# A decoder layer on one core: routing ranked in three parts, a shorter slot chain, and low-rank products in turns

## The chip, the core and the metric
The kernel runs on one core of a Trainium2 chip. The metric is device time in microseconds (us), the median of three executions. Everything is float32. The granted TensorE clock is given as a share of 2.4 GHz: 1.00 is 2.4 GHz, 0.50 is 1.2 GHz.

## The reference
One layer on x of 1024 tokens by 1024 columns:
```python
proj = x @ w_in                                # 3200 columns, four head groups
y_sb = stick_breaking_attention(q, k, v)       # 4 heads of 64
y_da = diff_attention(...)                     # 4 heads, two maps of 32 each
y_sc = b_gate * conv3(c_gate * h)
# RWKV-7: tokens mixed with their predecessor, then three low-rank products
log_decay = -exp(-0.5) * sigmoid(w0 + tanh(xw) @ w_up)   # rank 32
a = sigmoid(a0 + xa @ a_up)                              # rank 32
g = sigmoid(xg) @ g_up                                   # rank 64
y_rw = (recurrence(...) + bonus) * g
x = layer_norm(ALPHA * x + concat(...) @ w_out)
# mixture of experts, 16 experts in 4 groups of 4
affinity = sigmoid(x @ router_w); select = affinity + router_b
best_group = argmax(sum of the two largest select in each group)
idx = top 2 of select inside best_group; gate = affinity[idx] / sum
out = sum over e of combine[:, e] * (silu(x @ w_gate[e]) * (x @ w_up[e])) @ w_down[e]
x = layer_norm(ALPHA * x + out)
```

## The kernel before
Tokens lie in NT = 8 tiles of 128. Each engine runs its own list of instructions and waits on counting semaphores S[...]. On VectorE `link(ins)` makes an instruction increment `vchain` and waits for it at once.

**Projection into groups.** TensorE turns x and then makes NFILL = 50 fills `fill(n)`, each eight products into one PSUM bank (bank 4 + n % 4), lines L1411 and L1416; ScalarE evacuates them (`evac`, L734, L740). After fill 18 TensorE makes the twelve low-rank products `aux(0)` to `aux(11)` (L1426): a // 4 selects decay, rate or gate, that is rows 0 to 31, 32 to 63 or 64 to 127 of the same operand, and a % 4 the half of the channels and of the tokens. They go through banks 0 to 3 in that order, ScalarE evacuates all twelve (L759 with exp, L761 as copy), and product a waits for eviction a - 4. VectorE waits for the four decay evictions and goes on with the sigmoid (L971, L972), scans and, later, the convolution (from L1030), which follows GpSimd's product L672, which follows fill 25. TensorE asks for results of this chain again after fill 29 and after fill 36.

**Planned stage.** The recurrence, both attentions, the output projection and the routing products stand in an order that `make_plan` computes. It holds lanes of steps with a cost in us and dependencies. It takes, again and again, the candidate with the earliest start, which is the later of its engine's free time and each dependency's end plus HOP = 0.4; ties go by a rank. Each engine then issues its steps in that order. Tile i of the output projection is `pj`, in two column halves of four parts; VectorE adds the residual (`sum`, L1203) and takes the statistics (`st`, L1171 to L1175); ScalarE computes 1/sd and the normalised tile (`nm`, L830 to L837); VectorE multiplies by the gain (`gn`, L1165); GpSimd adds the bias (`bs`, L686); TensorE turns the tile (`ro`, L1386, eight products into banks 4 and 5); ScalarE copies it (`rc`, L885); TensorE multiplies it by the router (`rm`, L1645); ScalarE takes exp(-logit) (`re`, L890). In the planner's own clock the end of this stage is: sum(7, 1) 476.84 to 477.49, re(6) 477.53 to 477.73, st(7) 477.89 to 479.49, nm(7) from 479.89, gn(7) from 482.29; earlier, re(3) ends at 465.19, gn(6) at 466.12, and sum(7, 0) starts at 467.60.

**Routing.** When all eight tiles are through `re`, VectorE ranks them together (L1238 to L1266): affinity, group scores, ranks by pairwise tests, the selection `rk`. TensorE counts it (L1656, L1658). VectorE makes slot numbers, gates and, per token, place and block (L1278 to L1317), then the one-hot tiles (L1319 to L1321), which TensorE multiplies (L1662) to get the token of each slot. VectorE sets `ids_ready` (L1332). GpSimd gathers the rows of each block of 128 slots (L693), and the experts run block by block: `gather_turn` (turns, bank 0 and 1), `xg_copy` on ScalarE (L901), `up` (L1685), `gate_exp` (L906), `gated` on VectorE (L1340 to L1346), `turn_h`, `down` (L1708). SP loads expert weights five ahead; after `ids_ready` it waits for the two first gathers, then issues `load_down(4, 4)`, whose destination lies over the routing tiles. The first blocks are issued so:
```python
# TensorE                      # ScalarE
gather_turn(0)                 # xg_copy(0)
gather_turn(1)                 # xg_copy(1)
up(0)                          # gate_exp(0)
```


## Time and profile before
| | us |
|---|---|
| median of 3 runs (1253.85 to 1259.67) | 1256.6 |
| profiled execution | 1258.1 |
| its span | 1256.1 |
| TensorE busy | 1073.2 (85%) |
| VectorE busy | 614.1 (49%) |
| ScalarE busy | 381.7 (30%) |

The span is what the profiler saw of that execution; 2.0 us lie around it. Busy shares are averages over stages with different limits, and a stage has to be read by itself. In the chain of waits, TensorE holds 66% of the span, VectorE 22%, DMA 5%. The mean granted clock is 0.927.

### The profile page before, as it was taken

To read this page: it belongs to the slowest core of one execution; us is meant where nothing else is said; L and a number is where in the kernel's file an instruction comes from. 1 tells how busy PE (TensorE), PEld (TensorE's weight loads), DVE (VectorE), ACT (ScalarE), POOL (GpSimd) and SP (SyncE) were. 2 spreads that over 40 slices of the span, in tenths; PEclk is the share of its full clock that TensorE was granted. 3 is DMA by queue.
4 is the path that set the end of the run, shared out by engine and by line. 5 is a ranking of instruction groups with operands and counts; after the bars stand their busy time and mean duration, and the time that the engine had idled before them with its cause. 6 is when DMAs were issued, how large, how long until landed. Compare 5 with 4: busy or idle time off the path is not lost.

```text
span 1256.1 us, 18555 instructions
## 1 busy us (share of the span) xinstructions
PE 1073.2 (85%) x7700; PEld 596.6 (47%) x7700; DVE 614.1 (49%) x1035; ACT 381.7 (30%) x728; POOL 119.9 (10%) x91
## 2 busy tenths in 40 slices
PE   7999999999998988888998999996289999976400
PEld 4444444444445777666774445564244444432100
DVE  2131493460004978688797678522622232222197
ACT  0000220210003665565465465532021221211042
POOL 0021000100001000010100001010010000000174
PEclk9999979999999999899998999997589999988755
DMA  7281101001100000000007100054449998699262
GB/s 240 83 312 47 34 17 35 16 0 34 50 1 2 3 2 3 2 3 2 3 3 287 65 17 18 34 218 150 181 163 368 346 357 325 243 372 370 98 232 110
DMA packets 54439, 152.21 MB, mean 121 GB/s; under 512 B 8108, under 2 KB 32973, under 8 KB 47693
## 3 DMA queue, kind: packets, MB, share of 16 engines
q1 hardware_dynamic: 49164, 132.05, 28.5%
q0 software_dynamic: 5184, 18.88, 4.1%
q8 instruction: 67, 1.10, 0.4%
q14 instruction: 24, 0.19, 0.0%
HBM read 123.91 MB, written 27.00 MB: 120 GB/s over the span
## 4 chain that ended last, share of the span: by engine, by line
PE 66%; DVE 22%; DMA 5%; ACT 3%; issue 2%; SPq 1%; POOL 0%; POOLq 0%; DVEq 0%; ACTq 0%
PE pb L1416 23%; PE pb L1685 10%; PE pb L1626 8%; PE pb L1492 6%; PE pb L1411 4%; PE pb L1386 3%; DVE arena L1133 3%; DVE mixT L1342 2%; PE pz L1565 2%; PE pz L1386 2%; DVE arena L1375 2%; DMA mid<-in_moe_w_in 2%; DVE arena L1129 1%; PE pz L1549 1%; PE pb L1594 1%
## 5 line engine op out<-in xcount | busy, mean ns | idle before, releaser
L1416 PE MATMUL pb<-arena 128*128 128x512 f32 x672 | 291.9, 596 | 1.8 <-DVE arena L978 1.8
L1416 PEld LDWEIGHTS pb<-arena 128*128 128x128 f32 x672 | 127.9, 191 | 162.7 <-issue 161.6
L1492 PE MATMUL pb<-arena 64*64 64x64 f32 x2944 | 111.5, 226 | 14.8 <-DVE arena L1090 5.5
L1626 PE MATMUL pb<-mid,mixT 128*128 128x512 f32 x256 | 120.5, 606 | 1.3 <-DMA mid<-in_w_out 1.3
L1492 PEld LDWEIGHTS pb<-arena 64*64 64x64 f32 x2944 | 99.3, 139 | 34.7 <-issue 10.4
L1340 DVE TENSOR_SCALAR mixT<-mixT 128x256 f32<-128x256 f32 x20 | 5.9, 294 | 195.2 <-ACT mixT L906 195.2
L1685 PE MATMUL pb<-mid,mixT 128*128 128x512 f32 (+1 forms) x160 | 67.4, 636 | 13.4 <-DMA mid<-in_moe_w_in 6.7
L740 ACT ACTIVATE mid<-pb 128x512 f32<-128x512 f32 x26 | 15.5, 597 | 185.2 <-PE pb L1416 185.2
L1386 PE MATMUL pb<-cst,arena 128*128 128x128 f32 x352 | 60.5, 288 | 9.6 <-POOL arena L686 6.7
L1626 PEld LDWEIGHTS pb<-mid,mixT 128*128 128x128 f32 x256 | 46.2, 194 | 46.4 <-issue 45.7
L807 ACT ACTIVATE arena<-pb 128x512 f32<-128x512 f32 (+3 forms) x96 | 46.4, 483 | 55.2 <-PE pb L1386 55.0
L1386 PEld LDWEIGHTS pb<-cst,arena 128*128 128x128 f32 x352 | 40.5, 143 | 32.3 <-issue 15.8
L1411 PE MATMUL pb<-arena 128*128 128x512 f32 x128 | 55.3, 592 | 0.0
L798 ACT ACTIVATE arena<-pz,stat 128x128 f32<-128x128 f32 (+7 forms) x64 | 47.0, 739 | 21.6 <-DVE stat L1148 21.3
L906 ACT ACTIVATE mixT<-pb 128x256 f32<-128x256 f32 x20 | 7.7, 383 | 141.4 <-PE pb L1685 141.4
L1148 DVE TENSOR_REDUCE stat<-pz 128x1 f32<-128x128 f32 (+7 forms) x64 | 48.5, 758 | 2.2
L1685 PEld LDWEIGHTS pb<-mid,mixT 128*128 128x128 f32 (+1 forms) x160 | 25.4, 179 | 44.4 <-issue 44.4
L1133 DVE TENSOR_TENSOR_SCAN arena<-cst,arena 128x128 f32<-128x128 f32 (+7 forms) x32 | 44.2, 1380 | 0.2
L679 POOL TENSOR_TENSOR arena<-arena,cst 128x256 f32<-128x256 f32 x8 | 7.7, 965 | 375.4 <-DVE arena L1086 375.4
L1162 DVE MEMSET mid<- 128x128 f32 x1 | 0.2, 165 | 88.6 <-PE pb L1416 88.6
L1565 PE MATMUL pz<-qk 32*128 32x512 f32 (+3 forms) x192 | 40.2, 529 | 2.5 <-DVE arena L1136 1.2
L1685 PE MATMUL pb<-vt,mixT 128*128 128x512 f32 (+1 forms) x80 | 39.0, 646 | 3.1 <-DMA arena<-in_moe_w_in 3.1
(242 smaller groups left out, 1596.6 us busy)
## 6 DMA issues: line engine op xcount, KB each, us to landing
mid<-in_moe_w_in SPq DMA_DIRECT2D x10, 2048.0 KB, 12.6
arena<-in_w_in SPq DMA_DIRECT2D x21, 512.0 KB, 3.9
vt<-in_moe_w_in SPq DMA_DIRECT2D x5, 2048.0 KB, 12.2
arena<-in_moe_w_in SPq DMA_DIRECT2D x5, 2048.0 KB, 12.3
mid<-in_moe_w_down SPq DMA_DIRECT2D x10, 1024.0 KB, 9.6
y_d<-mixT SPq DMA_DIRECT2D x20, 512.0 KB, 6.5
arena<-in_moe_w_down SPq DMA_DIRECT2D x9, 1024.0 KB, 7.1
qk<-in_moe_w_in SPq DMA_DIRECT2D x8, 1024.0 KB, 12.3
```

The lines of the kernel that those rows point to most:

```text
L798: A((bufS, bufE)[m][p][:, 0:n], da_logits(it, m), ACT.Exp, bias=stat[:, 16 + 4 * p + m:17 + 4 * p + m], accum_out=stat[:, 18 + 4 * p + m:1 ...
L807: A(bufT[p][:, k0:k1, :], bank[4][:, 0:(k1 - k0) * P].rearrange("p (k t) -> p k t", t=P), ACT.Copy).then_inc(S["at_wT"], 1)
L1133: link(V.tensor_tensor_scan(bufE[p][:, rev], cst[:, ONES, 0:1].to_broadcast([P, n]), bufS[p][:, rev], 0.0, ALU.mult, ALU.add))
L1148: V.tensor_reduce(stat[:, 16 + 4 * p + m:17 + 4 * p + m], z, AX.X, ALU.max, negate=True).then_inc(S["da_max"], 1)
L1342: V.reciprocal(e, e).then_inc(S["gate_step"], 1)
L1386: return nc.tensor.transpose(o, i, C(IDENT))
L1411: last = MM(o, xT[:, k, t * P:(t + 1) * P], wv[:, k, :], start=k == 0, stop=k == KD - 1)
L1416: last = MM(o, wring[:, t % 4, k, :], xT[:, k, half * 512:(half + 1) * 512], start=k == 0, stop=k == KD - 1)
L1492: mm = MM(o[hs, q, :], lhs, rhs, start=first, stop=final)
L1565: last = MM(da_logits(it, m)[:, c:e], qk[lo:lo + 32, 4 + j, i * P:(i + 1) * P], qk[lo:lo + 32, 6 + j, c:e], start=True, stop=True)
L1626: last = MM(bank[6 + c], mixT[:, k, i * P:(i + 1) * P], wout[k][:, c * 512:(c + 1) * 512], start=n == 0, stop=n == 7)
L1685: last = MM(bank[4 + b % 2][rows, :], xgT[b % 2][:, k, rows], up_rows(load, k), start=k == 0, stop=k == KD - 1)
```

## The change
- Low-rank products (`low_rank`): four turns, each the decay, rate and gate product of one quarter, into banks 0, 1, 2 or 4, 5, 3. ScalarE evacuates decay and rate, VectorE copies the gate product. From the third turn on TensorE waits for the evictions of two turns before; VectorE's sigmoid waits for seven of ScalarE's evictions.
- The normalisation of tile 7: ScalarE computes only 1/sd; VectorE applies mean, 1/sd, gain and bias in two column halves (`scalar_tensor_tensor`, two per half). Turns, copies and the router product of tile 7 wait half by half. GpSimd takes no part.
- Ranking: a function `route_select(lo, hi)` for tiles 0 to 3, 4 to 6 and 7. The first two are planner steps `rs` on VectorE, cost 5.5, due after re(3) and re(6), with the last rank in ties. The best group comes from maxima and an ordering constant. Instructions of two chains alternate, each waiting by `need` for its own predecessor only (`mark` counts without waiting).
- Slots: constants are prepared earlier, two chains alternate, the block comes from rounding by adding and subtracting a large constant, and the gates are computed after `ids_ready`; SP waits for them ahead of `load_down(4, 4)`.
- `up(0)` is issued ahead of `gather_turn(1)` on TensorE. ScalarE's order stays.

```diff
...
+EARLY = [(0, 4), (4, NT - 1)]
...
-        add("act", ("nm", i), 2.0, ("st", i))
-        add("dve", ("gn", i), 1.15, ("nm", i))
-        add("pool", ("bs", i), 2.4, ("gn", i))
-        add("pe", ("ro", i), 0.9, ("bs", i), ("dr", NT - 1), ("rc", i - 1) if i else None)
+        last = i == NT - 1
+        add("act", ("nm", i), 0.6 if last else 2.0, ("st", i))
+        add("dve", ("gn", i), 2.9 if last else 1.15, ("nm", i))
+        if not last:
+            add("pool", ("bs", i), 2.4, ("gn", i))
+        add("pe", ("ro", i), 0.9, ("gn" if last else "bs", i), ("dr", NT - 1), ("rc", i - 1) if i else None)
         add("act", ("rc", i), 1.3, ("ro", i), ("rm", i - 1) if i else None)
...
+    for n, (lo, hi) in enumerate(EARLY):
+        add("dve", ("rs", n), 5.5, ("re", hi - 1))
...
+    sp.wait_ge(S["gates_done"], 1)
...
-            for a in range(12):
-                what, j, half = a // 4, a // 2 % 2, a % 2
...
+            for q in range(4):
+                j, half = q // 2, q % 2
+                for what in range(2):
+                    act.wait_ge(S["low_done"], 3 * q + what + 1)
...
+                    A(dst, low_bank(what, q), ACT.Exp, bias=stat[:, 2 * what + j:2 * what + j + 1], scale=-1.0).then_inc(S["aux_evac"], 1)
...
+        elif step == "nm" and which[0] == NT - 1:
...
+            A(rstd, var, ACT.Ln, bias=small[:, 34:35]).then_inc(S["achain"], 1)
+            links[0] += 1
+            act.wait_ge(S["achain"], links[0])
+            A(rstd, rstd, ACT.Exp, scale=-0.5).then_inc(S["ln_norm"], 1)
...
+            a = A(x1T[:, 0:4, :], bank[4].rearrange("p (k t) -> p k t", t=P), ACT.Copy)
+            if last:
+                a.then_inc(S["x1_half_tev"], 1)
+                act.wait_ge(S["x1_t"], NT)
+            A(x1T[:, 4:8, :], bank[5].rearrange("p (k t) -> p k t", t=P), ACT.Copy).then_inc(S["x1_tev"], 1)
...
-    v.wait_ge(S["aux_evac"], 4)
+    for q in range(4):
+        v.wait_ge(S["low_done"], 3 * q + 3)
+        V.tensor_copy(M67[:, q // 2, q % 2 * 512:(q % 2 + 1) * 512], low_bank(2, q)).then_inc(S["gate_copied"], 1)
+    v.wait_ge(S["aux_evac"], 7)
...
+    def route_select(lo, hi):
...
+        v.wait_ge(S["rl_ev"], hi)
+        need(mark(TS(rl[:, tiles_], rl[:, tiles_], 1.0, None, ALU.add)))
+        need(mark(V.reciprocal(a, rl[:, tiles_])))
+        need(mark(TT(sel[:, tiles_], a, rbias[:, :].unsqueeze(1).to_broadcast([P, n, NE]), ALU.add)))
+        TT(t[0], s4[:, :, 0], s4[:, :, 1], ALU.max)
...
+        g_at = mark(TT(t[3], s4[:, :, 2], s4[:, :, 3], ALU.min))
+        for d, c in enumerate(cmps, 1):
+            last = TT(c, s4[:, :, 0:EPG - d], s4[:, :, d:EPG], ALU.is_ge)
+        r_at = mark(last)
...
+        need(g_at)
+        TT(g, t[0], t[2], ALU.max)
+        TT(t[4], t[0], t[2], ALU.min)
+        g_at = mark(TT(t[5], t[1], t[3], ALU.max))
+        r_at = add_rank(1)
+        need(g_at)
+        g_at = mark(TT(t[4], t[4], t[5], ALU.max))
+        r_at = take_rank(1)
+        need(g_at)
+        g_at = mark(TT(g, g, t[4], ALU.add))
+        r_at = add_rank(2)
+        need(g_at)
+        g_at = mark(V.tensor_reduce(top, g4, AX.X, ALU.max))
+        r_at = take_rank(2)
+        need(g_at)
...
+        need(g_at)
+        g_at = mark(V.tensor_reduce(top, g4, AX.X, ALU.max))
+        need(r_at)
+        r_at = mark(TS(rank, rank, 2.0, None, ALU.is_lt))
+        need(g_at)
+        g_at = mark(TT(order, order, top.unsqueeze(2).to_broadcast([P, n, EPG]), ALU.is_equal))
+        need(g_at)
+        TT(rank, rank, gfirst[:, groups].unsqueeze(2).to_broadcast([P, EPG * n, EPG]), ALU.mult).then_inc(S["route_sel"], 1)
...
+                _, _, minus, rstd = fin_stat(NT - 1)
+                v.wait_ge(S["ln_norm"], NT)
+                for c in range(2):
+                    h_ = slice(c * 512, (c + 1) * 512)
+                    part = x1[:, NT - 1, h_]
+                    link(STT(part, part, minus, gb[:, 0, h_], ALU.add, ALU.mult))
+                    last = STT(part, part, rstd, gb[:, 1, h_], ALU.mult, ALU.add)
+                    if c == 0:
+                        last.then_inc(S["x1_half"], 1)
+                        v.wait_ge(S["x1_ready"], NT - 1)
+                last.then_inc(S["x1_ready"], 1)
+        elif step == "rs":
+            route_select(*EARLY[which[0]])
...
+    route_select(NT - 1, NT)
...
-    link(TT(starts, ends, nb, ALU.subtract))
...
-    link(TT(pos, pos, bank[0][:, 0:NT * NE].rearrange("p (i e) -> p i e", i=NT), ALU.add))
-    link(STT(tmp, pos, float(P), starts.unsqueeze(1).to_broadcast([P, NT, NE]), ALU.is_ge, ALU.mult))
-    link(TT(pos, pos, first.unsqueeze(1).to_broadcast([P, NT, NE]), ALU.add))
-    link(TT(pos, pos, tmp, ALU.add))
-    link(TT(pos, pos, rk, ALU.mult))
...
-    link(V.tensor_reduce(lo, pos, AX.X, ALU.add))
-    link(TT(lo, lo, hi, ALU.subtract))
+    need(u_at)
+    m_at = mark(TT(more, counts.unsqueeze(2).to_broadcast([P, NE, NH // 2]), small[:, 56:56 + NH // 2].unsqueeze(1).to_broadcast([P, NE, NH // 2]), ALU.is_gt))
+    p_at = mark(TT(pos, upto.rearrange("p (e i) -> p i e", e=NE), tot.rearrange("p (e i) -> p i e", e=NE), ALU.subtract))
+    need(m_at)
+    m_at = mark(V.tensor_reduce(nb, more, AX.X, ALU.add))
+    need(p_at)
+    p_at = mark(TT(pos, pos, bank[0][:, 0:NT * NE].rearrange("p (i e) -> p i e", i=NT), ALU.add))
+    need(m_at)
+    m_at = mark(V.tensor_tensor_scan(ends, cst[:, ONES, 0:NE], nb, 0.0, ALU.mult, ALU.add))
+    need(p_at)
+    p_at = mark(TT(base, pos, first.unsqueeze(1).to_broadcast([P, NT, NE]), ALU.add))
+    need(m_at)
+    m_at = mark(TT(starts, ends, nb, ALU.subtract))
+    need(m_at)
+    need(mark(STT(starts, starts, float(CH), shift, ALU.mult, ALU.add)))
+    need(mark(STT(tmp, pos, float(P), starts.unsqueeze(1).to_broadcast([P, NT, NE]), ALU.is_ge, ALU.mult)))
+    need(mark(TT(pos, base, tmp, ALU.add)))
...
+    h_at = mark(V.tensor_reduce(hi, pos, AX.X, ALU.max))
+    need(mark(V.tensor_reduce(lo, pos, AX.X, ALU.add)))
+    need(mark(TT(lo, lo, hi, ALU.subtract)))
+    need(mark(TS(slotf, both, -1.0, None, ALU.add)))
...
-        link(V.tensor_reduce(gates[:, s, :], tmp, AX.X, ALU.add))
-        link(TT(gates[:, s, :], gates[:, s, :], den, ALU.mult))
...
-    link(V.tensor_reduce(blk, starts_before, AX.X, ALU.add))
-    link(TS(blk, blk, -1.0, None, ALU.add))
-    link(STT(place, blk, -float(P), both, ALU.mult, ALU.add))
-    link(V.tensor_copy(tokf, tok[:, :]))
+    b_at = mark(TS(blk, slotf, 1.0 / P, -0.5 + 0.5 / P, ALU.mult, ALU.add))
+    V.tensor_copy(slots.rearrange("p s i -> p (s i)"), slotf)
+    need(b_at)
+    need(mark(TS(blk, blk, 12582912.0, None, ALU.add)))
+    need(mark(TS(blk, blk, -12582912.0, None, ALU.add)))
+    need(mark(STT(place, blk, -float(P), slotf, ALU.mult, ALU.add)))
...
+    need(mark(TT(cmb, aff, rk, ALU.mult)))
+    d_at = mark(V.tensor_reduce(den, cmb, AX.X, ALU.add))
+    for s, w in enumerate((hi, lo)):
+        need(mark(TT(tmp, pos, w.unsqueeze(2).to_broadcast([P, NT, NE]), ALU.is_equal)))
+        need(mark(TT(tmp, tmp, cmb, ALU.mult)))
+        need(mark(V.tensor_reduce(gates[:, s, :], tmp, AX.X, ALU.add)))
+    need(mark(V.reciprocal(den, den)))
+    for s in range(2):
+        last = TT(gates[:, s, :], gates[:, s, :], den, ALU.mult)
+    last.then_inc(S["gates_done"], 1)
...
+    def low_rank(q):
+        j, half = q // 2, q % 2
+        if q >= 2:
+            pe.wait_ge(S["aux_evac"], 2 * q - 2)
+            pe.wait_ge(S["gate_copied"], q - 1)
+        for what, (lo, hi) in enumerate(((0, 32), (32, 64), (64, 128))):
+            MM(low_bank(what, q), low_up[lo:hi, j * P:(j + 1) * P], rw[lo:hi, 6, 1 + half * 512:1 + (half + 1) * 512], start=True, stop=True).then_inc(S["low_done"], 1)
...
             pe.wait_ge(S["bias_evac"], 4)
-            for a in range(12):
-                aux(a)
+            pe.wait_ge(S["fill_evac"], 18)
+            for q in range(4):
+                low_rank(q)
+        if n == 19:
+            pe.wait_ge(S["aux_evac"], 8)
+            pe.wait_ge(S["gate_copied"], 4)
...
             pe.wait_ge(S["x1_tev"], i)
-        for k in range(KD):
-            last = turn(bank[4 + k // 4][:, (k % 4) * P:(k % 4 + 1) * P], x1[:, i, k * P:(k + 1) * P])
+        for c in range(2):
+            if last_tile and c == 1:
+                pe.wait_ge(S["x1_ready"], NT)
+            for k in range(4 * c, 4 * c + 4):
...
             pe.wait_ge(S["rl_ev"], i)
         for k in range(KD):
+            if i == NT - 1 and k == 4:
+                pe.wait_ge(S["x1_tev"], NT)
             last = MM(bank[0][:, 0:NE], x1T[:, k, :], rwr[:, k, :], start=k == 0, stop=k == KD - 1)
         last.then_inc(S["rl_done"], 1)
...
     gather_turn(0)
+    up(0)
     gather_turn(1)
-    up(0)
...
```

## Rows read from the trace of the kernel before

**Rows 1.** Chain of waits: start us, us, engine, what is written, line, count
```profile
784.82 1.92 PE pz L1565 x8
...
867.25 2.35 POOL arena L686
...
872.79 3.61 PE pz L1645 x16
897.73 7.05 PE pz L1662 x32
...
913.31 1.94 PE pz L1386 x8
915.25 9.00 PE pb L1685 x16
```

**Rows 2.** VectorE in order of time: start us, us, line, operation, [idle before]
```profile
223.87 0.75 DVE L1030 TENSOR_SCALAR mixT<-mid,conv 128x1024 f32<-128x1024 f32 x1 [25.37 <-POOL mid L672]
...
861.31 0.69 DVE L1203 SCALAR_TENSOR_TENSOR arena<-arena,pb 128x512 f32<-128x512 f32 x1 [11.40 <-PE pb L1626]
...
863.60 0.15 DVE L1175 TENSOR_SCALAR stat<-stat 128x1 f32<-128x1 f32 x1
...
876.63 0.23 DVE L1238 TENSOR_SCALAR arena<-arena 128x128 f32<-128x128 f32 x1 [8.88 <-ACT arena L890]
876.90 0.95 DVE L1239 RECIPROCAL arena<-arena 128x128 f32<-128x128 f32 x1
...
881.87 0.35 DVE L1256 TENSOR_TENSOR mixT<-arena 128x24 f32<-128x24 f32 x3
...
883.11 0.17 DVE L1259 TENSOR_TENSOR arena<-arena,mixT 128x8 f32<-128x8 f32 x1
883.32 0.17 DVE L1260 TENSOR_TENSOR arena<-arena,mixT 128x8 f32<-128x8 f32 x1
...
884.01 0.29 DVE L1266 TENSOR_TENSOR arena<-arena 128x128 f32<-128x128 f32 x1
...
884.98 0.20 DVE L1271 RECIPROCAL arena<-arena 128x8 f32<-128x8 f32 x1
885.68 0.42 DVE L1278 TENSOR_TENSOR_SCAN mixT<-mixT,pz 128x128 f32<-128x128 f32 x1 [0.50 <-PE pz L1658]
...
895.66 1.23 DVE L1319 TENSOR_TENSOR mixT<-cst,arena 128x1024 f32<-128x1024 f32 x1
```

**Rows 3.** ScalarE in order of time around the last tile, same columns
```profile
846.58 0.18 ACT L890 ACTIVATE arena<-pz 128x16 f32<-128x16 f32 x1 [2.03 <-PE pz L1645]
...
863.00 0.18 ACT L890 ACTIVATE arena<-pz 128x16 f32<-128x16 f32 x1 [2.33 <-PE pz L1645]
...
871.65 1.08 ACT L885 ACTIVATE mid<-pb 128x512 f32<-128x512 f32 x2 [5.74 <-PE pb L1386]
```

**Rows 4.** TensorE in order of time: low-rank products, then a turn of an expert
```profile
154.22 14.31 PE L1426 MATMUL pz<-mid,low_up 32*128 32x512 f32 x24
...
928.09 1.06 PE L1386 MATMUL pz<-cst,mixT 128*128 128x128 f32 x8
```

**Rows 5.** Stretches of the low-rank stage: busy by engine, granted clock, DMA share, GB/s
```profile
154.20:158.20 4.00, 4.00 (x14) 2.25 (x14) 0.00 (x0) 2.90 (x5) 0.00 (x0) 1.00 0.00 0
158.20:168.50 10.30, 10.30 (x13) 3.16 (x11) 9.79 (x2) 4.71 (x8) 0.00 (x0) 0.50 0.00 0
168.50:171.90 3.40, 3.40 (x5) 1.48 (x5) 3.40 (x1) 0.60 (x1) 0.00 (x0) 0.50 0.00 0
```

**Rows 6.** TensorE's weight loads in the low-rank stage, in order of time
```profile
156.05 0.61 PEld L1426 LDWEIGHTS pz<-mid,low_up 32*128 32x128 f32 x4 [0.24 <-issue]
...
159.51 0.33 PEld L1426 LDWEIGHTS pz<-mid,low_up 32*128 32x128 f32 x1 [0.52 <-issue]
161.34 0.50 PEld L1426 LDWEIGHTS pz<-mid,low_up 64*128 64x128 f32 x2 [1.50 <-ACT mixT L759]
...
168.47 0.50 PEld L1416 LDWEIGHTS pb<-arena 128*128 128x128 f32 x2 [1.50 <-issue]
```

More of the change, by code:

```diff
@@ L1279, in _ @@
[L1279 removed]
+            first = small[:, 40:56]
+            u_at = mark(V.tensor_tensor_scan(upto, go_on, tot, 0.0, ALU.mult, ALU.add))
             counts = upto[:, NT - 1:NT * NE:NT]
[L1281 to L1282 removed]
```

175 lines of the change are left out of this document (85 added, 90 removed).

## The prediction
> **What bounds the kernel now.** I read the page first (busy shares, slices, chain shares), then the chain of waits from 850 us on, then each engine in order of time through the same stretch. Until 861.3 us TensorE sets the pace. Then the last tile goes through a serial stretch: normalisation on ScalarE, the bias on GpSimd, transposes, router, 7.7 us of ranking on VectorE, counting, 10 us of slot arithmetic, one-hot tiles, 32 products of 7.05 us, gather, first expert [rows 1, 2]. From 915 us TensorE again sets the pace, so a microsecond taken out of this stretch should arrive at the end. The second place is the low-rank stage at 154 us: TensorE is occupied for all of it, and nothing later in the projection waits for anything but TensorE. VectorE idles 25.37 us before the convolution at 223.87 [rows 2], which itself follows TensorE's fills. So what is gained or lost on TensorE there also arrives.
>
> **1. Tile 7's normalisation in halves.** The sum is taken against times of the trace. The statistics end at 863.75 (863.60 + 0.15). Before: ScalarE's pass over the tile, VectorE's gain, GpSimd's bias 867.25 + 2.35 = 869.60, eight transposes at the low clock (1.94 us, the same operation as in [rows 1]), copies 1.09, router 3.61 [rows 1, 3]; VectorE's ranking starts at 876.63 [rows 2]. After: four VectorE passes over 512 columns replace them. The trace has that operation on 512 columns at 0.69 us, reading PSUM [rows 2]; with a link of 0.03 a half takes 1.41 us, both 2.82.
> But VectorE isn't free at 863.75. The order is written by the planner, whose candidate with the earliest start goes first, in the planner's own costs. There step st(7) starts at 477.89 and ends at 479.49; re(6) ends at 477.73, so with the hop of 0.4 rs(1), the ranking of tiles 4 to 6, is ready at 478.13: after st(7) has started, before it ends. It starts at 479.49. gn(7) is ready only at 479.49 + 0.4 + 0.6 + 0.4 = 480.89. So rs(1) stands between st(7) and gn(7), on the path. On the chip re(6) is done at 863.18 [rows 3], so it doesn't wait, it just occupies VectorE. Its length (48 columns, 12 groups): eight memsets 0.33; +1, reciprocal, bias 0.22 + 0.48 + 0.23 (the reciprocal between the 0.95 of 128 columns and the 0.20 of 8 [rows 2]); four group maxima and minima and three pair tests 0.65; then ten rounds of two alternating chains. A dependent small operation follows after 0.21 us (883.11 to 883.32), while three independent ones need 0.35 together [rows 2], so a round of one operation of each chain costs about 0.21: 2.1. Sum 4.0 us, to 867.75.
> gn(7) then delivers its first half at 869.2 and the second at 870.6. Transposes of the first half 869.2 to 870.2, of the second to 871.6, its copy (half of 1.09) to 872.2; the router's first four tiles 871.7 to 873.5, the other four to 875.3, exp and semaphores 0.3: the ranking of tile 7 can start at 875.7 instead of 876.6. **Gain 0.9** (bounds: 0 to 4.5, the upper if rs(1) lay elsewhere).
> rs(0) stands after gn(6), waits for re(3), done at 846.76 [rows 3], and takes 4.2 us; the sum of tile 7's first half moves from about 849 to 851. Nobody needs it before 861.3. Cost nothing; if it were twice as long, still nothing.
>
> **2. Ranking of tile 7 alone.** Before, 876.63 to 884.30: 7.67 us [rows 2]. After: memsets lie in the wait; +1 0.22, reciprocal of 16 columns 0.28, bias 0.21, seven independent operations 0.56, ten rounds 2.1: 3.4. **Gain 4.3** (bounds 2 to 5). The count products (1.22 us) and their semaphore stay.
>
> **3. Slots.** Before, 885.68 to 895.66: 9.98 us until the first one-hot tile [rows 2]. After, the critical chain is: scan 0.45, more 0.42, its reduction 0.45 (behind the position subtraction), scan 0.22, subtract 0.25, combine 0.21, four 128-column links of 0.32 (0.29 of the row at 884.01 and 0.03 [rows 2]), with the second reduction 0.52, then seven small ones at 0.21. That is 0.45+0.42+0.45+0.22+0.25+0.21+1.28+0.52+1.47 = 5.3; say 5.0, since the rest overlaps. **Gain 5.0** (bounds 4 to 5.5). The gates, now behind ids_ready, take about 3.2 us beside the gather: from the end of the one-hot products, 897.73 + 7.05 = 904.8, to the second turn at 913.31 [rows 1] nobody asks for them. SP's new wait, with the load of the fifth expert's down weights and all later loads queued behind it, stands behind SP's wait for both gathers, which ends later; without that cover it would cost those 3.2 us in the loads alone. The one-hot products (7.05 us) stay.
> The Trainium skill (VectorE: DVE Perf Modes, The DRAIN you can't avoid) states that the next operation doesn't start until the pipe is empty, and that leaving out semaphores between chained ones gains nothing. By that the two chains of a ranking would not hide each other; the trace disagrees, with 0.35 us for three independent operations [rows 2]. Its price is a rival below.
>
> **4. up(0) ahead of gather_turn(1).** Removes from the front of up(0) the second turn, 1.94 us [rows 1]. But ScalarE's order is unchanged: xg_copy(0), xg_copy(1), gate_exp(0). The first gate's exp now waits for the second turn (1.06 us at the high clock [rows 4]) and its copies (1.09) plus two semaphores, 2.25. That is +0.3. Besides, up(0) ran at the low clock for its first 4 us and took 9.00 us; the turn no longer runs at the low clock, matmuls do in its place, which costs up to 1.0 more if the clock rises at the same distance from the gather. **Loss 0.6** (bounds -0.8 to +1.3).
>
> **5. Low-rank products in turns.** Twelve products of two passes each, 14.3 us [rows 4]. 13 passes ran in the first 4.0 us at granted clock 1.00 (2.4 GHz; the 14th of the row is the last fill's), the rest at 0.50 (1.2 GHz), and the clock came back only at 171.9, 3.4 us into the next fill [rows 5]; so 10.3 us of stage and 3.4 of fill are at half speed. At the low clock a pass of one row part follows its predecessor after 0.33 + 0.52 = 0.85 us [rows 6], so at the high one after 0.43. Neighbouring parts of 32 rows overlap: the loads at 156.05 (four within 0.61 us) run ahead [rows 6], and the attention's logits put eight passes into 1.92 us [rows 1], 0.24 each. Now the third product of each turn has 64 rows. When the trace goes from 32 to 64 rows, at 161.34, the load waits 1.50 us, like the one at 168.47 that goes to 128 rows, against 0.52 without a change of form [rows 6], though rows 64 to 127 were idle and its eviction was long done. So the form change lets the array run empty. A turn is then: two 32-row products overlapped, until 1.4 us; the 64-row one 0.93 more: 2.3 us, four turns 9.3 at the high clock. In the first 4.0 us that makes 10 passes, fewer than the 13 of before. Nothing says that the clock stays up with less in flight; I let it fall at the same point, and the remaining 5.3 us become 10.3. Stage 14.3: **gain 0** (bounds: loss 1.7, one more stretch of 3.4 us at half speed; gain 10.2, rival A). The evictions split over ScalarE and VectorE are faster than these products, and VectorE's sigmoid moves later by less than the stage is long, 14.3, inside the 25.37 us idle.
> The Trainium skill (TensorEngine Tiling (Array Packing), Key Properties) says that changing the tiling mode, not just the tile, drains the engine; the 1.50 us of 161.34 agrees. Without a drain the sum would be 10.2 us larger.
>
> **Sum.** 0.9 + 4.3 + 5.0 - 0.6 + 0 = 9.6 us. Against the profiled execution: span 1256.1 to 1246.5, time 1258.1 to 1248.5. That execution is 1.5 above the median, so the median goes from 1256.6 to **1247.0**.
>
> **Rivals.**
> A. The three row parts do overlap. Then a product costs 0.43 us as in the logits row, twelve 5.2 plus 0.6 of waits for evictions: 5.8 instead of 14.3, and with three parts in flight the clock may stay up, which saves the fill's 1.7 (half of 3.4) too: 10.2. Time 1236.8. For it the load at 156.05, against it the one at 161.34 [rows 6]. The Trainium skill (TensorE: Matmul & The Clock Gate, Why this matters for your kernels, on small-K matmuls) promises this concurrency for distinct row groups. Chance 0.12.
> B. The array drains, but the clock doesn't fall, or for one stretch only: 14.3 to 9.3 and the 1.7, so 6.7 at most. Time 1240.3. Chance 0.1; against it, the clock stayed at 0.50 up to 168.5 although 64-row passes ran without a gap [rows 5].
> C. No overlap of chains on VectorE: 28 operations a ranking at 0.21 make 5.9, not 3.4, rs(1) 2.3 more, slots 0.8: 5.6 of the gain go. Time 1252.6, within 0.5%. Chance 0.08.
> D. Slower: the clock. The order of products up to 861 us is fixed, but after a shifted projection the low-clock stretches fall elsewhere among attention and recurrence. One stretch of 3.4 us costs 1.7; to be slower by 0.5% it would take ten more than now (17 us). Time 1263. Nothing in the trace speaks for so many. Chance 0.02.
>
> **Chances.** Forecast 0.68, its own range 1243.5 to 1250. Faster by over 0.5% (6.3 us, about what a measurement of this kernel can tell from no change; the three runs spread 5.8) holds for A, B and most of the forecast: 0.88. Within 0.5%: C and the forecast's upper tail, 0.1. Slower 0.02. Range 1236 to 1251.5: A and B inside, C left out.
>
> **What would show it.** VectorE: a ranking of 3.9 us between the statistics and the gain of tile 7; 3.4 us from the last router exp to the count products; 5.0 from the scan to the first one-hot. TensorE: L1426's successor still some 14 us later, the clock at 0.50 from about 158, and a load that waits at each 32/64 change. The first expert's exp some 20.1 us after the last one-hot product, where its products ended after 924.25 - 904.78 = 19.5 [rows 1]. Wrong if rs(1) isn't on the path, if the low-rank stage takes under 8 us, or if the gates or the SP queue's new wait hold the weights back.

## The result, and the profile after

| | before | after |
|---|---|---|
| median, us (lowest to highest, 4 runs each) | 1255.3 (1253.9 to 1259.7) | 1234.1 (1232.1 to 1236.2) |
| ratio, 95% interval | | 0.9844 (0.9816 to 0.9872) |
| profiled execution, us | 1258.1 | 1236.2 |
| its span, us | 1256.1 | 1234.2 |

The ratio is 1.6% less time, 19.6 us (16.1 to 23.1). Forecast were 1247.0 us and 9.6 us less, and 1234.1 lies 1.9 us under the low end of the range. It is about twice the forecast gain, and that surplus is what has to be explained. (The forecast set out from 1256.6, the median of three executions; with a fourth it is 1255.3. The ratios here and below aren't quotients of the medians beside them, so a difference taken from each can be 1 to 3 us apart.)

The page of the kernel after: span, busy share of TensorE and VectorE, and the granted clock in 40 slices.
```profile
span 1234.2 us, 18625 instructions
...
PE 1062.5 (86%) x7700; PEld 589.7 (48%) x7700; DVE 620.3 (50%) x1106; ACT 377.6 (31%) x722; POOL 117.5 (10%) x90
...
PEclk9999999999999999899998999998599999989755
```
TensorE issues the same 7700 products and is busy 10.7 us less. No product was taken away, so its busy time can have changed through the clock and through overlap alone.

TensorE in order of time through the low-rank stage, after (start us, us, line, operation, count):
```profile
152.33 2.18 PE L1514 MATMUL pz<-mid,low_up 32*128 32x512 f32 x6
154.44 1.13 PE L1514 MATMUL pb<-mid,low_up 32*128 32x512 f32 x4
155.50 3.23 PE L1514 MATMUL pz<-mid,low_up 64*128 64x512 f32 x8
158.66 1.13 PE L1514 MATMUL pb<-mid,low_up 32*128 32x512 f32 x4
159.72 1.12 PE L1514 MATMUL pz<-mid,low_up 64*128 64x512 f32 x2
160.78 14.43 PE L1505 MATMUL pb<-arena 128*128 128x512 f32 x33
```
The fill after the stage starts at 160.78: the stage takes 8.45 us, where it took 14.25 (154.22 to 168.47, [rows 4, 6]). A product stands in these rows as two passes, and a 32-row pass is one of the decay or rate products, which use 32 rows of the array. A group of four 32-row passes (decay and rate, two passes each) starts 1.06 us before the 64-row pair that follows it (154.44 to 155.50), and the pair starts 1.06 before the next group, so a turn is 2.11 us.

Stretches of the same stage, after (busy us by engine, then granted clock, DMA share, GB/s):
```profile
152.30:156.30 4.00, 4.00 (x13) 1.19 (x12) 0.69 (x1) 2.56 (x5) 0.00 (x0) 1.00 0.00 0
156.30:160.80 4.50, 4.50 (x14) 1.21 (x13) 1.38 (x2) 2.80 (x5) 0.00 (x0) 1.00 0.00 0
160.80:165.00 4.20, 4.20 (x11) 1.98 (x11) 4.08 (x3) 0.29 (x1) 0.00 (x0) 1.00 0.00 0
```
The clock is 1.00 (2.4 GHz) in all three, where [rows 5] had 0.50 (1.2 GHz) for 10.3 us of stage and 3.4 us of fill.

TensorE's weight loads there, after (in brackets the idle time before):
```profile
153.38 0.29 PEld L1514 LDWEIGHTS pz<-mid,low_up 64*128 64x128 f32 x2 [0.76 <-issue]
154.44 0.30 PEld L1514 LDWEIGHTS pb<-mid,low_up 32*128 32x128 f32 x4 [0.76 <-issue]
...
161.31 0.19 PEld L1505 LDWEIGHTS pb<-arena 128*128 128x128 f32 x1 [0.24 <-issue]
```
A load that changes the form waits 0.76 us and one that doesn't waits 0.24. These are the 1.50 and 0.52 of [rows 6] at twice the clock. So the array does run empty at each change between 32 and 64 rows, as forecast. The Trainium skill (TensorEngine Tiling (Array Packing), Key Properties) says that a change of the tiling mode drains the engine; the 0.76 us agrees.

VectorE in order of time around the last tile, after:
```profile
852.50 0.69 DVE L1313 SCALAR_TENSOR_TENSOR arena<-arena,pb 128x512 f32<-128x512 f32 x1 [8.66 <-PE pb L1721]
...
854.79 0.15 DVE L1201 TENSOR_SCALAR stat<-stat 128x1 f32<-128x1 f32 x1
...
855.11 0.19 DVE L1239 TENSOR_SCALAR arena<-arena 128x48 f32<-128x48 f32 x1
...
858.71 0.74 DVE L1329 SCALAR_TENSOR_TENSOR arena<-arena,stat,qk 128x512 f32<-128x512 f32 x1
...
866.41 0.17 DVE L1239 TENSOR_SCALAR arena<-arena 128x16 f32<-128x16 f32 x1 [4.17 <-ACT arena L913]
...
869.36 0.17 DVE L1285 TENSOR_TENSOR arena<-arena 128x16 f32<-128x16 f32 x1
870.91 0.42 DVE L1360 TENSOR_TENSOR_SCAN mixT<-mixT,pz 128x128 f32<-128x128 f32 x1 [1.39 <-PE pz L1767]
...
875.93 1.22 DVE L1397 TENSOR_TENSOR mixT<-cst,arena 128x1024 f32<-128x1024 f32 x1
...
888.05 0.24 DVE L1420 TENSOR_TENSOR gates<-gates,arena 128x8 f32<-128x8 f32 x2
```
Row by row: the ranking of tiles 4 to 6 stands between the statistics and the gain of tile 7 (854.90 with its first memset, to 858.71). The ranking of tile 7 runs from 866.41 to 869.53. From the scan to the first one-hot tile it is 5.02 us. The gates end at 888.29, before the gather has landed.

TensorE in order of time from the one-hot products to the second expert, and two ScalarE rows between them, after:
```profile
878.01 7.03 PE L1771 MATMUL pz<-mixT 128*128 128x32 f32 x32 [7.20 <-DVE mixT L1399]
890.40 1.97 PE L1475 MATMUL pz<-cst,mixT 128*128 128x128 f32 x8 [5.35 <-DMA mixT<-x_d,slot_tok]
893.54 8.93 PE L1794 MATMUL pb<-vt,mixT 128*128 128x512 f32 x16 [1.18 <-ACT mixT L924]
902.31 1.04 PE L1475 MATMUL pz<-cst,mixT 128*128 128x128 f32 x8
907.83 0.70 PE L1475 MATMUL pb<-cst,mixT 128*128 128x128 f32 x2 [4.48 <-DVE mixT L1435]
908.33 1.91 PE L1475 MATMUL pz<-cst,mixT 128*128 128x128 f32 x8
...
903.39 1.09 ACT L924 ACTIVATE mixT<-pz 128x512 f32<-128x512 f32 x2 [9.89 <-PE pz L1475]
904.36 0.39 ACT L929 ACTIVATE mixT<-pb 128x256 f32<-128x256 f32 x1
```
The second turn now follows `up(0)`; the gate's exp (904.36) waits behind the copies of that turn (903.39). TensorE then stands idle for 4.48 us, and the turn at 908.33 takes 1.91 instead of the 1.06 of [rows 4].

Granted clock around that idle time, after, same columns as above:
```profile
903.00:907.40 4.40, 0.35 (x4) 0.16 (x2) 2.51 (x4) 1.36 (x3) 0.94 (x1) 1.00 0.89 313
907.40:911.00 3.60, 3.17 (x12) 2.67 (x13) 0.38 (x1) 1.10 (x3) 0.48 (x1) 0.53 0.84 348
```
The clock is at 1.00 while TensorE stands idle and at its low level when it resumes.

**Where the 21.9 us of the two profiled executions lie.** Each line is the length of a stretch before and after, from the rows named or shown above. The last two lines also use the start of the second expert's reciprocal on VectorE (936.80 before, 918.26 after) and the end of VectorE's last pass over the output (1250.43 and 1228.56).

| stretch | before | after | gain | forecast |
|---|---|---|---|---|
| start to the first low-rank product | 154.22 | 152.33 | 1.9 | 0 |
| low-rank stage | 14.25 | 8.45 | 5.8 | 0 |
| from there to the last sum of tile 7 | 692.84 | 691.72 | 1.1 | 0 |
| to the ranking that ends last | 15.32 | 13.91 | 1.4 | 0.9 |
| to the scan | 9.05 | 4.50 | 4.6 | 4.3 |
| to the first one-hot tile | 9.98 | 5.02 | 5.0 | 5.0 |
| to the second expert's reciprocal | 41.14 | 42.33 | -1.2 | -0.6 |
| to the end | 313.63 | 310.30 | 3.3 | 0 |

Routing up to the one-hot tile gave 10.9 for 10.2 forecast. The low-rank stage, forecast at nothing, is the largest single term. The third line holds what the fill behind that stage gains by running at the high clock, 1.7 us; so the low-rank part makes 7.5 of the 21.9, and 0.6 went lost elsewhere in those 692 us, where no run says. The first line is not the change's: TensorE's code ahead of fill 18 is the same in all kernels of this study, and thirteen profiles of changed kernels have the first low-rank product between 152.33 and 152.93, the one of before at 154.22. It fits that this profiled execution (1258.1) was 2.8 us above the median of 1255.3. In the last line, the waits of TensorE for expert weights are part of it: 16.5 us in all before, 14.2 after; the other 1.0 isn't traced.

### The profile page after: what moved, and what is told of

Its sections match the earlier page's. It is cut to its first block, busy times and chain, and to the rows that moved or that the text cites. A ratio compares the mean times of both kernels' runs of the same rounds, so it can differ in the third digit from the quotient of the medians.

```text
span 1234.2 us, 18625 instructions
## 1 busy us (share of the span) xinstructions
PE 1062.5 (86%) x7700; PEld 589.7 (48%) x7700; DVE 620.3 (50%) x1106; ACT 377.6 (31%) x722; POOL 117.5 (10%) x90
## 4 chain that ended last, share of the span: by engine, by line
PE 66%; DVE 22%; DMA 5%; ACT 3%; issue 2%; SPq 1%; POOL 0%; POOLq 0%; DVEq 0%; ACTq 0%
PE pb L1505 23%; PE pb L1794 11%; PE pb L1721 9%; PE pb L1587 6%; PE pb L1500 4%; PE pb L1475 3%; DVE arena L1159 3%; DVE mixT L1431 2%; PE pz L1660 2%; DVE arena L1464 2%; PE pz L1475 2%; DVE arena L1155 1%; DMA mid<-in_moe_w_in 1%; PE pz L1644 1%; PE pb L1689 1%
## 5 line engine op out<-in xcount | busy, mean ns | idle before, releaser
L1587 PEld LDWEIGHTS pb<-arena 64*64 64x64 f32 x2944 | 97.9, 138 | 35.8 <-issue 10.3
L807 ACT ACTIVATE arena<-pz,stat 128x128 f32<-128x128 f32 (+7 forms) x64 | 47.0, 739 | 21.3 <-DVE stat L1174 21.0
```

What stands on the lines that cost most here:

```text
L807: A((bufS, bufE)[m][p][:, 0:n], da_logits(it, m), ACT.Exp, bias=stat[:, 16 + 4 * p + m:17 + 4 * p + m], accum_out=stat[:, 18 + 4 * p + m:1 ...
L1587: mm = MM(o[hs, q, :], lhs, rhs, start=first, stop=final)
```

## Experiments

All kernels compute the whole layer. The ratio is to the kernel before on the same chip, with its 95% interval; "us" is the median. Three groups of four ran with before at 1255.7, 1255.9 and 1255.8.

| kernel | us | ratio | stage, us | clock in it |
|---|---|---|---|---|
| low-rank part alone | 1246.0 | 0.9942 (0.9922 to 0.9961) | 8.45 | 1.00 |
| routing alone | 1244.1 | 0.9928 (0.9904 to 0.9953) | 12.7 | falls |
| gate product between | 1239.7 | 0.9892 (0.9862 to 0.9922) | 9.49 | 1.00 |
| all products in one form | 1237.0 | 0.9870 (0.9844 to 0.9896) | 7.07 | 1.00 |
| the whole change again | 1236.2 | 0.9848 (0.9823 to 0.9873) | 8.45 | 1.00 |
| ranking behind the gain | 1233.2 | 0.9821 (0.9797 to 0.9845) | as whole | 1.00 |
| gate's exp first | 1232.3 | 0.9821 (0.9795 to 0.9846) | as whole | 1.00 |
| turn first | 1236.2 | 0.9843 (0.9818 to 0.9868) | as whole | 1.00 |
| each part alone | 1248.2 | 0.9942 (0.9921 to 0.9964) | 18.8 | falls |
| old order on 64 rows | 1238.7 | 0.9864 (0.9831 to 0.9897) | 9.0 | 1.00 |
| no interleaving | 1241.2 | 0.9882 (0.9848 to 0.9916) | as whole | 1.00 |
| both moves | 1231.8 | 0.9806 (0.9783 to 0.9829) | as whole | 1.00 |

### The two halves of the change
Low-rank part alone: the products, evictions and waits of the turns on the routing of before.
```diff
-                    for a in range(12):
-                        aux(a)
+                    for q in range(4):
+                        low_rank(q)
```


> The kernel before with the low-rank change alone (turns, banks, evictions); routing, tile 7's normalisation and the expert order as before. Theory 1 (the array runs empty at each change between 32 and 64 rows, and the clock stays at 1.00 because two parts are worked on at once): stage 8.5 us instead of 14.3, the next fill at full clock, 7.5 us faster than the kernel before. Theory 2 (the clock's fall was a matter of alignment, and the order does little): 0 to 3 us faster on average, and the fall is seen in this kernel too.


Routing alone: everything else, with the old low-rank order.
```diff
-                    for q in range(4):
-                        low_rank(q)
+                    for a in range(12):
+                        aux(a)
```


> The whole change without the low-rank part. By the stretches of the two traces the routing stretch gives 10.9 us, the first two experts lose 1.2, so 9 to 11 us faster than before; with the theory that the 2 us shorter wait for weights near the end belongs to the change, up to 13. The low-rank stage must show 14.3 us and a clock at 0.50 from some 4 us after its start, as before, if the order is the cause (theory 1); at 1.00 in this run, alignment is (theory 2).


By the ratios the low-rank part is worth 7.3 us (5 to 10) and routing 9.0 (6 to 12). That is 16.3 together, against 19.6 and 19.1 for the whole; the intervals take that in. By the medians they are 9.7 and 11.6, 21.3 together. The forecast had 0 for the first and 9.6 for the second. So routing came out near the forecast by either, and the step that failed is the low-rank one. With the old order the clock falls again:

Stretches of the stage, routing alone:
```profile
152.50:156.50 4.00, 4.00 (x14) 1.89 (x12) 0.00 (x0) 2.66 (x4) 0.00 (x0) 1.00 0.00 0
156.50:160.00 3.50, 3.50 (x8) 1.55 (x7) 2.59 (x2) 3.00 (x5) 0.00 (x0) 0.78 0.00 0
160.00:164.00 4.00, 4.00 (x6) 1.53 (x5) 4.00 (x1) 1.20 (x2) 0.00 (x0) 0.50 0.00 0
```
A mean of 0.78 between 1.00 and 0.50 puts the fall 1.5 us before 160.0, so at 158.5, 5.5 us into the stage; in [rows 5] it came 4.0 us into it.

### Which order holds the clock
The gate product between the two others, so that decay and rate of one turn are apart:
```diff
-                for what, (lo, hi) in enumerate(((0, 32), (32, 64), (64, 128))):
+                for what, lo, hi in ((0, 0, 32), (2, 64, 128), (1, 32, 64)):
```


> The whole change with the order decay, gate, rate inside a turn, so that the 64-row product stands between the two 32-row ones: every product is alone and every one is followed by a change of form. Theory 1: a turn costs 3 x 1.05 = 3.2 us, stage 12.7 at full clock, and with less in flight the clock falls, which makes it about 17: 4 to 11 us slower than the whole change. If the array did not run empty at a change of form, three products would overlap more evenly and nothing is lost. If only the clock's alignment counts: exactly 4.2 us slower, clock at 1.00.


All products on 64 rows, by weights padded with zero rows, in the same order:
```diff
-                for what, (lo, hi) in enumerate(((0, 32), (32, 64), (64, 128))):
-                    MM(low_bank(what, q), low_up[lo:hi, j * P:(j + 1) * P],
+                for what, weights, lo, hi in ((0, low_z[:, 0, :], 0, 64), (2, low_up[64:128, :], 64, 128), (1, low_z[:, 1, :], 0, 64)):
+                    MM(low_bank(what, q), weights[:, j * P:(j + 1) * P],
```


> The whole change with decay and rate weights padded by zero rows to 64 rows, order decay, gate, rate: every product of the stage has 64 rows, so no change of form. If the change of form is what costs: no load waits 0.76 us inside the stage, a turn costs 1.72 us (four passes on rows 0 to 63, the gate beside them), stage 7.3 us instead of 8.45, 1.1 us faster than the whole change. If it isn't: the two products that shared the array now follow one another, same 2.1 us a turn or more, and no gain.


The first missed. TensorE in order of time, gate product between:
```profile
154.70 0.69 PE L1514 MATMUL pb<-mid,low_up 32*128 32x512 f32 x1
155.22 0.59 PE L1514 MATMUL pz<-mid,low_up 32*128 32x512 f32 x1
155.23 0.59 PE L1514 MATMUL pb<-mid,low_up 32*128 32x512 f32 x1
155.75 1.12 PE L1514 MATMUL pz<-mid,low_up 64*128 64x512 f32 x2
```
The rate product of one turn (into pz) and the decay product of the next (into pb) lie side by side, second passes at 155.22 and 155.23. Two products are neighbours across the seam of the loop as well, so only the first decay and the last rate product stood alone. The stage grew by one gap of 1.04, to 9.49, and not to twelve products one after the other, and the clock stayed. The median is 3.5 us above that of the whole change, more than the 1.0 of the stage; the intervals (from 0.9862 and up to 0.9873) still overlap, and the rest stays open.

The second confirms the drain. TensorE's weight loads, one form:
```profile
152.61 0.18 PEld L1517 LDWEIGHTS pz<-mid,qk 64*128 64x128 f32 x1 [0.76 <-issue]
...
154.43 0.19 PEld L1517 LDWEIGHTS pb<-mid,qk 64*128 64x128 f32 x1 [0.24 <-issue]
...
159.67 0.30 PEld L1508 LDWEIGHTS pb<-arena 128*128 128x128 f32 x2 [0.76 <-issue]
```
Between the change of form at the front and the one at the back no load waits 0.76 us, and the stage shrinks from 8.45 to 7.07, with 7.3 expected. Those 1.4 us can't be told from nothing in the ratio (0.9870 against 0.9844 and 0.9848).

That left the claim "parts side by side hold the clock" to be tested by a kernel of turns in which they are never side by side. No two parts together:
```diff
-                for what, (lo, hi) in enumerate(((0, 32), (32, 64), (64, 128))):
+                parts = ((0, 0, 32), (2, 64, 128), (1, 32, 64))
+                for what, lo, hi in parts[::-1] if q % 2 else parts:
```


> The whole change with the order decay, gate, rate in even turns and rate, gate, decay in odd ones: no two row parts are ever worked on together. Full-clock length of the stage: four gates and two single 32-row products at 1.06 each, three pairs of the same part at 1.9: 12.0 us instead of 8.45. Theory 1 (the clock falls when few rows are at work for some us, whatever their order): it falls here, stage 15 to 19 us, and part of the next fill at 0.50; 6 to 11 us slower than the whole change. Theory 2 (alignment): falls or not, by chance. Theory 3 (what counts is that TensorE is busy without a gap): it stays, 3.6 us slower.


Stretches, each part alone:
```profile
152.50:156.50 4.00, 4.00 (x9) 1.25 (x8) 0.69 (x1) 1.97 (x3) 0.00 (x0) 1.00 0.00 0
...
160.00:164.00 4.00, 4.00 (x6) 0.99 (x5) 0.25 (x1) 1.95 (x3) 0.00 (x0) 0.50 0.00 0
```
The same turns with the same twelve products, and the clock falls: the stage takes 18.8 us (152.52 to 171.35), and the kernel is 12 us slower than the whole change (1248.2 against 1236.2), a little more than the 6 to 11 expected. So turns as such don't hold it. Ten loads wait for a change of form here and nine in the whole change, in a shorter stage, so it isn't that the drains lie closer together. One more run kept the old order, without a drain inside a part, and changed only the rows of decay and rate:
```diff
-                    lo, hi = ((0, 32), (32, 64), (64, 128))[a // 4]
-                    mm = MM(bank[a % 4], low_up[lo:hi, j * P:(j + 1) * P],
+                    weights, lo, hi = ((low_z[:, 0, :], 0, 64), (low_z[:, 1, :], 0, 64), (low_up[64:128, :], 64, 128))[a // 4]
+                    mm = MM(bank[a % 4], weights[:, j * P:(j + 1) * P],
```


> The routing part of the change on the old low-rank stage (part after part, one at a time, four banks, ScalarE evacuates), but decay and rate weights padded by zero rows to 64. Nothing overlaps that did not before; only the rows at work double. Theory 1: the clock stays at 1.00, the stage takes about 10.3 us instead of 12.8 to 14.3, the next fill runs at full clock: 4 to 6 us faster than routing_only, ratio to before 0.989 to 0.988. If the turns as such hold the clock: it falls as in routing_only, no gain.


Stretches, old order on 64 rows:
```profile
152.60:157.00 4.40, 4.40 (x11) 1.97 (x11) 0.00 (x0) 3.28 (x5) 0.00 (x0) 1.00 0.00 0
157.00:161.60 4.60, 4.60 (x15) 1.90 (x13) 4.47 (x2) 3.91 (x8) 0.00 (x0) 1.00 0.00 0
```
It has the order of routing alone and takes 5.4 us less (1238.7 against 1244.1; by the ratios 8.0), most of it because the clock stays up. The first stretch has 11 passes in 4.40 us, fewer than the 14 in 4.00 of [rows 5] after which the clock fell (each count with one of the last fill), so it isn't the number of passes either. The stage was 9.0 us and not 10.3, because the last rate products and the gate products lie in different rows and overlap from 157.97 on; 1.3 us of the gain are this. This limits the test: up to there, 5.3 us into the stage, one part of 64 rows worked at a time and the clock held, and in routing alone it fell only at 5.5.

But parts side by side don't hold the clock by themselves either. The kernel before had them too:
```profile
156.91 0.43 PEld L1426 LDWEIGHTS pz<-mid,low_up 32*128 32x128 f32 x3 [0.24 <-issue]
```
With the four loads at 156.05 [rows 6] these are seven within 1.3 us, where one part at a time has one in 0.43. Decay and rate passes overlapped there from 156.2 to 157.9, and at 158.2 the clock fell; in routing alone they overlapped from 154.9 to 156.6.

Over all profiles, one for each kernel: the clock fell with the old order on 32 rows (before and routing alone, 4.0 and 5.5 us into the stage) and with each part alone (4.7). It stayed at 1.00 in eleven, of which eight have the turns of the change, and one each the gate product between, one form, and the old order on 64 rows. Ahead of the fall TensorE had begun 13 passes of 32 rows in 4.0 us, 16 of 32 rows in 5.5, and six of 32 rows with four of 64 in 4.7. In the first 4.0 us of the change it began eight of 32 rows and four of 64. So fewer rows were at work, over the same time, in the three that fell. When the stage starts is not the difference: at 152.92 in routing alone and at 152.93 in the kernel with both moves. Whether it is the rows themselves or something that goes with them isn't separated by any run.

### Whether the ranking of tiles 4 to 6 is on the path
One dependency more for the planner, so that it stands behind the gain of tile 7:
```diff
-                add("dve", ("rs", n), 5.5, ("re", hi - 1))
+                add("dve", ("rs", n), 5.5, ("re", hi - 1), ("gn", NT - 1) if n else None)
```


> The changed kernel once more, so that the three variants of this group have it on the same chip. Ratio to the kernel before 0.983 to 0.987; clock at 1.00 in the low-rank stage again if the order of the products is the cause.

> The changed kernel with the planner's step rs(1), the ranking of tiles 4 to 6, made due after gn(7), so that it stands behind tile 7's gain and before the ranking of tile 7. If it lies on the path as the forecast had it: gn(7) starts when ScalarE's 1/sd is there (855.5) instead of 858.7, and the 3.9 us of ranking fit into VectorE's idle 4.2 us while TensorE turns and routes tile 7: 3.1 us faster than the changed kernel. If it is covered anyway: no difference.


VectorE, ranking behind the gain:
```profile
854.97 0.15 DVE L1201 TENSOR_SCALAR stat<-stat 128x1 f32<-128x1 f32 x1
855.72 0.75 DVE L1329 SCALAR_TENSOR_TENSOR arena<-arena,stat,qk 128x512 f32<-128x512 f32 x1 [0.60 <-ACT stat L892]
...
863.43 0.17 DVE L1239 TENSOR_SCALAR arena<-arena 128x16 f32<-128x16 f32 x1 [0.33 <-ACT arena L913]
...
867.93 0.42 DVE L1360 TENSOR_TENSOR_SCAN mixT<-mixT,pz 128x128 f32<-128x128 f32 x1 [1.38 <-PE pz L1767]
```
From the subtraction at the end of the statistics to the scan it is 12.96 us, against 16.12 in the change as it stands (854.79 to 870.91). The 3.2 us are the ranking (3.8) less the 0.60 for which VectorE now waits for ScalarE's 1/sd ahead of the gain. Behind the gain the ranking costs nothing: it fits into the idle time there, of which 0.33 us are left instead of 4.17. The medians say 3.0 (1233.2 against 1236.2), 3.1 was expected; the intervals of the ratios overlap, so it is the trace that carries this. The forecast's reading of the planner holds.

### What the exchange of turn and `up(0)` costs
Exchange undone, and then, with the exchange, ScalarE's order changed:
```diff
-            up(0)
             gather_turn(1)
+            up(0)
```


> The changed kernel with the exchange of up(0) and gather_turn(1) undone. The forecast had the exchange as a loss of 0.6 us (-0.8 to +1.3), the two traces show 1.2 up to the second expert: 0.6 to 1.2 us faster than the changed kernel. If the exchange does what its place suggests (the first expert starts 2 us earlier): up to 1.9 slower.


```diff
-            xg_copy(1)
             gate_exp(0)
+            xg_copy(1)
```


> The changed kernel with ScalarE's first two steps of the expert loop exchanged: gate_exp(0) ahead of xg_copy(1). If the first gate's wait for the second turn and its copies costs 2.2 us and the longer gap lets the clock fall at the second expert: 2.2 to 3.6 us faster than the changed kernel. If the second expert's copies then come late for its products, the gain is lost there: 0 to 1.


Turn first is a miss: 0.9843 against 0.9848, no difference, where 0.6 to 1.2 us less were expected. In its profile the first expert's reciprocal does start earlier, 18.9 us after `ids_ready` (885.37 to 904.25) against 19.9 (885.26 to 905.11), but the clock falls behind TensorE's idle time as well (0.66 between 907 and 912), so the second expert starts 32.3 after it against 33.0. Seven tenths of a microsecond are under what the runs can tell.
TensorE, the first expert's last turn, in the kernel before and then with the turn first:
```profile
927.74 0.51 PE L1386 MATMUL pb<-cst,mixT 128*128 128x128 f32 x2 [3.50 <-DVE mixT L1346]
...
906.97 0.51 PE L1475 MATMUL pb<-cst,mixT 128*128 128x128 f32 x2 [3.50 <-DVE mixT L1435]
```
The same order gives the same 3.50 us of idle time, but the turn behind it took 1.06 us in the kernel before [rows 4] and 1.56 here. So the length of the idle time doesn't decide alone, and what the exchange as such costs stays open.
TensorE in order of time, gate's exp first:
```profile
899.38 1.05 PE L1475 MATMUL pz<-cst,mixT 128*128 128x128 f32 x8
903.05 0.51 PE L1475 MATMUL pb<-cst,mixT 128*128 128x128 f32 x2 [2.61 <-DVE mixT L1435]
903.39 1.06 PE L1475 MATMUL pz<-cst,mixT 128*128 128x128 f32 x8
```
The idle time is 2.61 instead of 4.48 and the turn behind it takes 1.06 instead of 1.91: the clock didn't fall. From `ids_ready` (882.24) to the second reciprocal (912.10) it is 29.9 us, 3.1 less than in the change. The medians say 3.9, though the intervals of the ratios overlap, and 2.2 to 3.6 was expected. Of the 3.1, 1.9 are the idle time and the rest is the clock behind it. So the order of ScalarE that the change kept costs about 3 us, part of it by a fall of the clock that the forecast did not have.

### Whether VectorE's chains hide each other (rival C)
Every link of the routing waits for itself at once:
```diff
                 ins.then_inc(S["vchain"], 1)
+                v.wait_ge(S["vchain"], chain[0])
                 return chain[0]

             def need(c):
-                v.wait_ge(S["vchain"], c)
+                pass
```


> The changed kernel with every counted VectorE instruction of routing waited for at once, as the kernel before did; same instructions, same order. By the forecast's rows the alternation hides about one small instruction of every two: ranking of tile 7 from 3.1 to about 4.4 us, rs(1) from 3.9 to 5.2, slots 5.0 to 5.9: 3 to 4 us slower than the changed kernel. By rival C (independent instructions do not overlap): no difference.


VectorE, ranking of tile 7 without interleaving:
```profile
866.53 0.18 DVE L1240 TENSOR_SCALAR arena<-arena 128x16 f32<-128x16 f32 x1 [4.17 <-ACT arena L913]
...
871.16 0.17 DVE L1286 TENSOR_TENSOR arena<-arena 128x16 f32<-128x16 f32 x1
```
The ranking of tile 7 takes 4.80 us instead of 3.12, that of tiles 4 to 6 5.5 instead of 3.8, and the slots 5.95 (872.71 to 878.66) instead of 5.02: 4.3 us together. The medians say 5.0 (1241.2 against 1236.2), with 3 to 4 expected; the ratios say 4.3, and their intervals overlap. So the chains do hide each other, the traces exclude rival C's mechanism, and its price of 5.6 was near.

### Both moves together
The edits of "ranking behind the gain" and "gate's exp first".


> The changed kernel with both orders corrected: rs(1) behind gn(7), and gate_exp(0) ahead of xg_copy(1). Alone they gave 3.0 and 3.9 us against the changed kernel of their group (medians); they lie one after the other on the path, so 6 to 7 us faster than the changed kernel, ratio to before 0.979 to 0.980, if both gains are real; 3 to 4 if one of them was scatter.


1231.8 us, ratio 0.9806 (0.9783 to 0.9829): the lowest of all. It is 5 us under the whole change by the ratios (0.9844 and 0.9848) and 2 to 4 by the medians (1234.1 and 1236.2), where 6 to 7 were expected, so this is a miss: the two gains didn't add up in full. Against the kernel before it is clearly faster. Against the change the intervals overlap by a little (0.9829 against 0.9816 and 0.9823). Padding to one form was not added to it.

## Why the prediction was wrong

**The step that failed is in part 5: "Nothing says that the clock stays up with less in flight; I let it fall at the same point".** The clock did not fall: it was 1.00 through the whole stage and the fill behind it. Most of the rest of that part held or nearly did: decay and rate overlap, the 64-row product doesn't, each change of form drains the array. The turn was 2.3 us by my sum and 2.11 on the chip, because the gap from one form to the next is 1.06 for either. Four turns at the high clock were 9.3 in my text and 8.45 in the trace, and the 5.0 us that I then added for the low clock were not there, nor the 1.7 of the fill. (5.3 us at half the clock would be 10.6 and not 10.3, which changes little.) That is rival B, to which I gave 0.10; its price was 6.7 and the experiment with the low-rank part alone has 7.3.

**Why the wrong assumption looked sound.** I counted passes: 10 in the first 4.0 us where before had 13. It was 12 on the chip, hardly fewer. And a count says nothing of how many rows work: all 13 of before had 32, and four of the 12 had 64. That this is what held the clock is the reading that fits all profiles, not one that a run shows by itself. The argument that I set against rival B, that the clock stayed at 0.50 while 64-row passes ran without a gap [rows 5], tells what a low clock does, not what holds a high one: the run with the old order on 64 rows keeps 1.00 with such passes (5.3 us of them one at a time), where the kernel before had them at 0.50 for 7 us. What keeps the clock up and what brings it back have to be read from different stretches. The weight was wrong too: the upper bound of this edit, 10.2 us, was larger than the whole forecast gain, its lower end and its estimate hung on one unmeasured fall of the clock, and the case between them got one chance in ten.

**Part 1, 0.9 forecast, 1.4 measured.** The ranking on the path took 3.8 (4.0 forecast), a half of the gain 1.44 (1.41 forecast); the rest is the router, 0.5 shorter from the second copy to its end. The bound of 4.5 for the case that the ranking lay elsewhere was a real gain left behind: 3.0 of it came back in an experiment.

**Part 2, 4.3 and 4.6; part 3, 5.0 and 5.0.** The ranking of tile 7 was 3.1 where 3.4 was forecast, since two chains of interleaved operations took less than the 0.21 a round that I put on them. The gates ended 2.1 us before the gather landed at 890.4; TensorE waited for weights less than before, not more. The Trainium skill (VectorE: DVE Perf Modes, The DRAIN you can't avoid) says that leaving out semaphores between chained operations gains nothing; the 4.3 us of the run without interleaving disagree for small operations that don't depend on each other. The same section of the Trainium skill says that a next operation that isn't held starts earlier, and with that the trace agrees: where two chains alternate in tile 7's ranking, one start follows the other after 0.10 us (868.28 to 868.38).

**Part 4, 0.6 and 1.2.** The exp did wait behind the second copies, but the loss wasn't where I had it. The first expert's exp came 19.3 us after the last one-hot product (885.04 to 904.36), against 19.5 before and 20.1 forecast, so nothing was lost up to there. Between the reciprocals of the first and the second expert it was 13.15 us (905.11 to 918.26) against 11.78 (925.02 to 936.80). The first expert's last turn follows its reciprocal after 2.72 us in both (905.11 to 907.83, 925.02 to 927.74), so these 1.4 us lie behind it, where the clock was low after 4.48 us of idle time and not after the 3.50 of before. The clock fell with the turn first too, so that the forecast had the sign right is partly luck.

**Outside the steps.** 1.9 us of the profiled pair are the late start of that one execution of before, and the median doesn't hold them in full. The 3.3 at the end are less waiting for weights and clock stretches that move; no run separates them.

## What to carry to other kernels

When a change alters how many rows of TensorE work at a time, work out its time at both clock levels first, and give the case "clock stays" weight until a row excludes it; here it fell where 32-row passes followed each other for 4.0 and 5.5 us. Look also at what a reordering does to the longest idle time of TensorE: with 1.9 us less of it the second expert started 3.1 earlier. And check a planner's order for work that fits equally well behind the step that others wait for: 3 us lay in one dependency.

## What the runs showed of the hardware that was not expected

- TensorE busy without any gap doesn't keep the clock up by itself. With 32-row passes, one at a time and for 1.7 us two side by side, the granted clock was 1.00 for 4.0 and 5.5 us, then 0.50; with 32-row products alone between 64-row ones it was 1.00 for 4.7 us, then 0.50. With pairs of 32-row products and 64-row ones in turns, or with 64 rows throughout, it stayed at 1.00 to the end of the stage, in eleven profiles of eleven.
- What holds the clock need not bring it back: 64-row passes at 0.50 stayed at 0.50 for 7 us before, and with the old order on 64 rows such passes at 1.00 stayed at 1.00.
- The same idle time of TensorE, 3.50 us, left the clock at 1.00 in the kernel before (the turn behind it took 1.06 us) and brought it down with the turn first (1.56).
- Products of the same form in different rows overlap wherever they are neighbours in the queue, across a loop's seam too (second passes at 155.22 and 155.23). The Trainium skill (TensorE: Matmul & The Clock Gate, The mechanism) says that a weight load for other rows is pulled ahead of running products; the four loads at 154.44 within 0.30 us agree.
- A change between 32, 64 and 128 rows costs a wait of 0.76 us at full clock and 1.50 at half, against 0.24 and 0.52 without one.
